# Expert gate and up weights read with the contraction index as chunk x 128 + partition

## What was changed

Gate and up weights are viewed with feature (4h + c) x 128 + p on partition p of chunk c in half h. A partition's 8 KB of a piece then come from four places, in runs of 2 KB. The down weights are read as before. The gather takes 128 consecutive features of `x` per chunk instead of every eighth one. Piece sizes, order, slots, waits and matmul counts stay.

```diff
-                experts = dict(eg=w_e_gate[layer].rearrange("e (p h c) n -> e p h (c n)", p=P, h=2),
-                               eu=w_e_up[layer].rearrange("e (p h c) n -> e p h (c n)", p=P, h=2),
+                experts = dict(eg=w_e_gate[layer].rearrange("e (h c p) n -> e p h c n", p=P, h=2),
+                               eu=w_e_up[layer].rearrange("e (h c p) n -> e p h c n", p=P, h=2),
                                ed=w_e_down[layer].rearrange("e (p h c) n -> e p h (c n)", p=P, h=2))
+
+                def piece(w, h, e):
+
+                    if w == "ed":
+                        return 1, SLOT, experts[w][e, :, h, :].rearrange("e p n -> p e n")
+                    return 4, 512, experts[w][e, :, h, :, :].rearrange("e p c n -> p (e c) n")
 
                 for g in range(QUADS):
                     for i, (w, h, e) in enumerate(MOE_PIECES):
-                        src = experts[w][g * QUAD + e:g * QUAD + e + 1, :, h, :].rearrange("e p n -> p e n")
-                        load(first + g * len(MOE_PIECES) + i, 1, SLOT, src)
+                        load(first + g * len(MOE_PIECES) + i, *piece(w, h, slice(g * QUAD + e, g * QUAD + e + 1)))
...
                             for t in range(3):
-                                ins = mm(b[:, (c % 4) * P:(c % 4 + 1) * P], x[0:NT[t], t, c:D:8], sel[0:NT[t], t, :], t == 0, t == 2)
+                                ins = mm(b[:, (c % 4) * P:(c % 4 + 1) * P], x[0:NT[t], t, c * P:c * P + P], sel[0:NT[t], t, :], t == 0, t == 2)
```

More of the change, by code:

```diff
@@ L1202, in more @@
                             for t in range(3):
-                                mm(banks[h][:, c * P:(c + 1) * P], x[0:NT[t], t, 4 * h + c:D:8], sel[0:NT[t], t, :], t == 0, t == 2)
+                                mm(banks[h][:, c * P:(c + 1) * P], x[0:NT[t], t, (4 * h + c) * P:(4 * h + c + 1) * P], sel[0:NT[t], t, :], t == 0, t == 2)
                     for t in range(3):
@@ L1529, in _ @@
                 job_done(act, (layer, "moe", QUADS - 1, "Y", 1))
-                experts = [w[layer].rearrange("e (p h c) n -> e p h (c n)", p=P, h=2) for w in (w_e_gate, w_e_up, w_e_down)]
+                experts = [w[layer].rearrange("e (h c p) n -> e p h c n", p=P, h=2) for w in (w_e_gate, w_e_up)]
+                experts.append(w_e_down[layer].rearrange("e (p h c) n -> e p h (c n)", p=P, h=2))
                 def more(g, n):
@@ L1538, in more @@
                         for e in range(QUAD):
-                            src = experts[r // 2][bass.ds(g * QUAD + e, 1), :, r % 2, :].rearrange("e p n -> p (e n)")
-                            act.dma_start(extra_w[e], src).then_inc(more_weights, 16)
+                            src = experts[r // 2][bass.ds(g * QUAD + e, 1), :, r % 2]
+                            if r < 4:
+                                dst = extra_w[e].rearrange("p (c n) -> p c n", c=4)
+                                act.dma_start(dst, src.rearrange("e p c n -> p (e c) n")).then_inc(more_weights, 16)
+                            else:
+                                act.dma_start(extra_w[e], src.rearrange("e p n -> p (e n)")).then_inc(more_weights, 16)
                         if r == 2:
```

## The computation

```
h = jax.nn.silu(xb @ w1[e]) * (xb @ w3[e])      # w1, w3: w_e_gate, w_e_up, each (1024, 512) for one expert
return h @ w2[e]                                # w2: w_e_down, (512, 1024)
```

## Where the time went without the edit

| what | value |
|---|---|
| median of 3 runs | 1900.63 us |
| profiled execution, its own time | 1899.75 us |
| its span | 1898.0 us |
| TensorE busy in matmuls | 1583.9 us, 83% |
| VectorE, ScalarE busy | 450.2 us (24%), 364.2 us (19%) |
| DMA traffic | 491.04 MB, mean 259 GB/s, 97458 packets |
| mean granted TensorE clock | 0.852 of full speed |

### Its profile

The page is one execution under the profiler, slowest core; times in us unless marked ns, Lnnn a source line. Parts: engine busy times, 40 slices in busy tenths (PEclk is TensorE's granted clock), DMA queues, the critical chain, the costliest instruction groups (busy, mean ns, idle before and its releaser), DMA issues.

```text
span 1898.0 us, 21122 instructions
## 1 busy us (share of the span) xinstructions
PE 1583.9 (83%) x8984; PEld 825.4 (43%) x8985; DVE 450.2 (24%) x1007; ACT 364.2 (19%) x727; POOL 49.5 (3%) x95
## 2 busy tenths in 40 slices
PE   6999879999877788777595997899999878798862
PEld 3456554455433244332252655544644432344420
DVE  2231651261101111010313427412611001110103
ACT  5632321121000000000276323211210000000002
POOL 1200000000000000000021000000000000000000
PEclk9999889988778787788797999799887778877786
DMA  8302304271999999999641032042819999999991
GB/s 296 100 0 89 134 12 153 103 291 68 419 426 425 427 426 426 426 426 425 258 160 46 1 133 95 12 162 89 343 69 426 425 426 425 426 426 426 426 426 77
DMA packets 97458, 491.04 MB, mean 259 GB/s; under 512 B 9264, under 2 KB 15184, under 8 KB 47696
## 3 DMA queue, kind: packets, MB, share of 16 engines
q1 hardware_dynamic: 92608, 478.16, 62.0%
q0 software_dynamic: 4752, 11.45, 1.9%
HBM read 486.69 MB, written 2.89 MB: 258 GB/s over the span
## 4 chain that ended last, share of the span: by engine, by line
PE 65%; DMA 21%; DVE 4%; ACT 4%; issue 3%; SPq 1%; DVEq 0%; POOL 0%; ACTq 0%
PE bank L745 62%; DMA ring<-in_w_e_up 12%; DMA arena<-in_w_e_up 6%; DMA ring<-in_w_e_down 3%; PE bank L772 2%; SPq L613 1%; DVE arena L1739 1%; PE bank L1167 1%; DMA ring<-in_w_in 1%; ACT L1250 1%; DVE arena L1740 1%; DVE arena L1957 1%; DVE arena L1772 1%; ACT arena L1523 0%; DVE x_sb L1572 0%
## 5 line engine op out<-in xcount | busy, mean ns | idle before, releaser
L745 PE MATMUL bank<-arena 128*32 128x512 f32 (+10 forms) x2424 | 439.2, 536 | 108.3 <-issue 36.1
L745 PE MATMUL bank<-ring,arena 128*32 128x512 f32 (+4 forms) x1896 | 402.1, 637 | 63.8 <-DMA xT<-in_w_e_up 31.9
L745 PE MATMUL bank<-ring,xT 128*32 128x128 f32 (+5 forms) x2496 | 448.4, 396 | 4.7 <-ACT xT L1264 1.5
L745 PEld LDWEIGHTS bank<-ring,xT 128*32 128x32 f32 (+1 forms) x2496 | 221.6, 143 | 217.4 <-issue 199.0
L745 PEld LDWEIGHTS bank<-arena 128*32 128x32 f32 (+5 forms) x2424 | 190.7, 154 | 283.6 <-issue 273.2
L745 PE MATMUL bank<-arena,x_sb 128*128 128x128 f32 (+1 forms) x768 | 250.9, 474 | 0.0
L745 PEld LDWEIGHTS bank<-ring,arena 128*32 128x32 f32 (+1 forms) x1896 | 120.1, 135 | 251.7 <-issue 235.2
L745 PEld LDWEIGHTS bank<-arena,x_sb 128*128 128x128 f32 (+1 forms) x768 | 202.0, 327 | 57.4 <-issue 46.7
L745 PE MATMUL bank<-cst,arena 128*32 128x512 f32 (+2 forms) x256 | 138.8, 685 | 26.3 <-DMA arena<-in_w_e_up 26.3
L745 PE MATMUL bank<-lb,arena 128*32 128x512 f32 x176 | 101.7, 733 | 26.5 <-DMA ring<-in_w_e_up 17.3
L745 PE MATMUL bank<-xT,arena 128*32 128x512 f32 x160 | 91.1, 723 | 0.0
(11 more groups left out here) (224 smaller groups left out, 888.1 us busy)
## 6 DMA issues: line engine op xcount, KB each, us to landing
ring<-in_w_e_up SPq DMA_DIRECT2D x64, 1024.0 KB, 24.4
arena<-in_w_e_gate SPq DMA_DIRECT2D x58, 1024.0 KB, 26.2
arena<-in_w_e_down SPq DMA_DIRECT2D x54, 1024.0 KB, 26.4
ring<-in_w_e_down SPq DMA_DIRECT2D x52, 1024.0 KB, 26.4
ring<-in_w_e_gate SPq DMA_DIRECT2D x50, 1024.0 KB, 27.1
arena<-in_w_e_up SPq DMA_DIRECT2D x42, 1024.0 KB, 25.2
ring<-in_w_in SPq DMA_DIRECT2D x32, 1024.0 KB, 8.8
cst<-in_w_e_gate SPq DMA_DIRECT2D x10, 1024.0 KB, 26.3
```

Of the source, the lines that this page charges most:

```text
L745: return pe.matmul(out, lhsT, rhs, start=first, stop=last, skip_group_check=True)
```

## On the chip

Run time went up by 0.91%.

The changed kernel takes 1918.3 us (median of 4 runs, 1917.46 to 1918.7) beside 1900.78 us for the kernel before. The ratio is 1.0091, with a 95% interval of 1.0073 to 1.0108: slower by 17.5 us, where 49 us were forecast.

The account below looks back on a forecast made before the run. The prediction took the DMA engines to bound the expert stages: 1900.6 us plus 57 us for 2 KB runs at 387 GB/s, minus 3 us for the gather, gave 1955 us, set to 1950 us, range 1918 to 1966 us.

Parts of the forecast that it names:

- What bounds the kernel: Both expert stages: DMA engines bound them at share 1.01 and 426 GB/s; TensorE's own work is hidden behind the stream.
- One reading behind this step: Expert stages: the chain of waits was read as TensorE waiting some 27 us in every quad for an up piece.
- The rate of 2 KB runs: Expert stream: gate and up pieces, 119.5 MB per layer, move at 387 GB/s instead of 426, 28.3 us more per layer.
- the dense stretch's few loads in flight and its addresses in HBM: Dense weights at 30 to 34 us: possible reasons why their 387 GB/s would not hold for a saturated queue.
- The gather: First gather of each layer, ahead of the saturated stream: consecutive features save at most 1.5 us per layer, 3 us in all.
- The sum: Whole kernel: 1900.6 + 57 - 3 = 1955 us, with the likeliest case put a little lower, at 1950 us.
- lowered to 1950 us by judgement: Whole kernel: 1950 us instead of 1955, as the short dense stretch holds landing delays and a deep queue may run better.
- a rate of 410 GB/s: Expert stream: alternative rate for the 2 KB runs, at which the sum would be 1920 us.
- The other side that the forecast named: Expert stream: 2 KB runs keep 426 GB/s, only the gather's gain is left, 1896 us; faster by over 0.2%: chance 0.06.
- Two of its side sums: Whole kernel: about 1964 us at 380 GB/s, and 1896 us at an unchanged 426 GB/s with only the gather's gain.

## Afterwards

### Why the direction was right and the size was not

**The main cause.** The changed kernel is slower because the expert stages are bound by the DMA engines, which stream the expert weights, and gate and up weights in 2 KB runs are four packets per 8 KB where there was one. With the runs changed alone the kernel took 1936.9 us, 36.6 us more than before; with the gather, the matmuls that collect a quad's tokens, changed alone to consecutive features it took 1882.8 us, 17.5 us less. Together they give 1918.3 us. About half of the stream's loss is hidden by a gain ahead of the stream, which comes from the gather and not from the loads.

**What bounds the kernel: right.** The forecast said that the stream of expert weights sets the pace of both expert stages and that TensorE's work inside the quads, the groups of four experts, is hidden. In the changed kernel the DMA share is 1.04 there and the rate about 408 GB/s instead of 426. With only the first gather of each layer changed the kernel took 1880.7 us, no more than with all of them changed: the gathers inside the quads are worth nothing. One reading behind this step was wrong: the forecast took 27.52 us in the chain for a wait of TensorE in every quad, but that is the time of one load from issue to landing. In the kernel before TensorE waited for up weights 69 us in all between 480 and 900 us, never more than 6.1 us at a time.

**The rate of 2 KB runs: mis-sized.** The forecast took 387 GB/s from a stretch of 4 us early in the kernel before, in which weights of the dense layers arrive in 2 KB runs, and applied it to 119.5 MB of gate and up weights per layer, 28.3 us more than at 426 GB/s. In layer 0 the stream became 17.8 us longer, so the mean rate was 119.5 MB / (280.6 + 17.8 us) = 400 GB/s. There are two rates: 387 GB/s when 2 KB runs go into the ring, the tile of eight weight slots that is allocated first in each partition, and about 409 GB/s when they go to the other slots. The dense stretch had filled the ring only, so it showed the lower one. With the ring allocated 11136 bytes further on, the changed kernel took 1904.5 us, 12 to 14 us less; the dense stretch moved at 408 GB/s instead of 387, and the 387 GB/s stretches of the expert stages rose to about 408. As an estimate, 119.5 MB at 409 GB/s are 11.6 us more per layer than at 426, 23 us for both, and the rest of the 36.6 us, 13 us, is the ring's. The forecast gave the dense stretch's few loads in flight and its addresses in HBM as what might not carry over; it was the destination. With the runs of a partition 4 KB apart in HBM instead of 256 KB, at the same length and with the strided gather, the kernel took 1936.5 us, the same as 1936.9 us: the source's spread does not matter here.

**The cost goes with the packets.** With runs of 4 KB and the strided gather the kernel took 1912.0 us, 12.4 us over the one before, a third of 36.6 us, for one additional packet per 8 KB instead of three. The ring's share is part of both figures: the 4 KB stream too dips, from about 420 to about 410 GB/s, about when ring slots are filled, but no run moved the ring with 4 KB runs. The Trainium skill, "DMA: Bandwidth & Descriptors", section "Why small descriptors are slow (HBM only)", gives a mechanism of this form: about 3 cycles per packet on top of one per 32 bytes. As an estimate from that page, 64 + 3 cycles for 2 KB against a quarter of 256 + 3 for 8 KB are 3.5% more, 426 / 1.035 = 412 GB/s. The 409 GB/s outside the ring nearly agree with it, the 387 GB/s inside it do not.

**The gather: mis-sized by far.** The forecast gave it 1.5 us per layer, a fifth of 24 matmuls in 8.11 us. That entry of the chain begins at 435.90 us, in the middle of the gather, which begins at 428.27 us. The whole gather is 48 matmuls in the trace, two for each of the 24 in the code, and takes 15.74 us; consecutive features bring it to 8.51 us, as a weight load of 128 columns falls from 331 to 190 ns. Besides, TensorE's granted clock fell to 0.50 (1.2 GHz) during the strided gather and stayed at 1.00 with the gather changed alone. The lower clock cost the gather's last two thirds about 1.2 us, an estimate from 0.34 us per weight load behind the fall and 0.30 us ahead of it, and it slowed the first gate products behind: the stretch between the gather and the stream fell from 29.45 to 26.80 us with the clock at 1.00. The stream starts when this work has freed the last slots, so nearly all of this gain reaches the end: with the gather changed alone the stream of layer 0 began at 464.80 us instead of 474.33 us, 9.5 us earlier, some 2 us were lost again in the work between the two streams, and the kernel gained 17.5 us over both layers. The Trainium skill's "SBUF — State Buffer", section "Door 1: The DMA port swizzle", has it that a float32 read may step by up to 4 elements, a line of 16 bytes, for free and pays beyond. The traces hold a stride of 1 at 190 ns and of 8 at 331 ns, which agrees; no run tried a stride between.

**The sum.** Forecast: +57 us for the stream, -3 us for the gather, lowered to 1950 us by judgement. Measured: +36.6 us and -17.5 us. Both errors point the same way, and the measured 1918.3 us lies at the very edge of the stated 1918 to 1966 us. The forecast also gave 1920 us for a rate of 410 GB/s; that this lies next to the measured time is luck, as it is made of 22 us for the stream and 3 us for the gather, where 36.6 and 17.5 us were measured. The other side that the forecast named, 2 KB runs at an unchanged 426 GB/s and 1896 us, did not come about either. Two of its side sums are slightly off: by its own terms 380 GB/s gives 1965 us and not 1964, and an unchanged rate with 3 us for the gather 1898 us and not 1896.

### What to carry to other kernels

Before a rate from one stretch of a trace is applied to another, compare the destinations as well as the length of the runs; a second stretch of the same run length (here one into another tile) would have given the range. Work that stands between the last stage and a saturated stream counts nearly in full if it frees the stream's slots, while the same work inside the stream counts for nothing: take its whole extent from the timeline, and not from a stretch that may begin in its middle. And when two halves of a change act on different resources, as the shorter runs and the consecutive gather here, price and try them apart: one won 17.5 us and the other lost 36.6 us, which the time of both together does not show.

### What the runs showed that was not expected

- The place of the destination in the partition changes the rate of short runs: 387 GB/s for 2 KB runs into the ring as the first tile of the partition (its slots 8192 bytes apart), 408 GB/s with the ring 11136 bytes further on, 12 to 14 us of the whole kernel. With 4 KB runs the same stretches show about 410 GB/s beside 420. With 8 KB runs the kernel before shows nothing of the sort, 426 GB/s in all long stretches. Which alignment matters, and why, was not tried.
- TensorE's granted clock fell from 1.00 to 0.50 while the strided gather ran back to back and rose again only about 5 us into the following products of 512 columns. With the gather changed alone to consecutive features it stayed at 1.00 in the same place. What in the strided gather the clock responds to was not tried by itself.
